# Expert sequence of a two-layer decoder: transposed blocks in banks 4 and 5, later waits for scatters, and another grouping of the last small item

### What does this kernel compute?

```python
def swiglu(h, w_gu, w_down, d_ff):
    gu = h @ w_gu
    return (jax.nn.silu(gu[..., :d_ff]) * gu[..., d_ff:]) @ w_down

def moe_swiglu(h, w_router, w_gu, w_down):
    logits = (h @ w_router).astype(jnp.float32)
    top_v, top_i = lax.top_k(logits, TOP_K)            # 2 of 8 experts per row
    gates = jax.nn.softmax(top_v, axis=-1)
    combine = jnp.sum(jax.nn.one_hot(top_i, N_EXPERTS) * gates[..., None], axis=-2)
    out = jnp.zeros(h.shape, jnp.float32)
    for e in range(N_EXPERTS):
        out = out + combine[..., e:e + 1] * swiglu(h, w_gu[e], w_down[e], D_FF_EXPERT)
    return out
```

### What was edited?

Three things change. The first five blocks of each large item (`EARLY`) leave `TURNS` and are written to banks 4 and 5 in turn, with two signals of their own (`t_turned` by PE, `t_free` by DVE); PE's first down tile of a large item waits until the fifth has been read, and the first two blocks of a later large item wait for the eviction of the one before it. The other turns are renumbered, 71 in place of 91. In POOL's queue the wait for a large item's scatter moves three tiles on, a small item's second scatter (with the wait for the first) three tiles on and the wait for the second six. The third small item's down groups become 4, 4, 3, 3 in place of 3, 3, 3, 3, 2: it ends at tile 284 and no longer at 289, so nine tiles of L3 follow it in place of four.

```diff
--- before.py
+++ after.py
@@ -456,7 +456,7 @@
         LARGE = [[(True, l, k) for k in g] for l in range(MANY)
                  for g in [range(4 * j, 4 * j + 4) for j in range(7)] + [range(28, 33), range(33, 38), range(38, 42)]]
         SMALL = []
-        for k_, sizes in enumerate(((3, 3, 2, 2, 2, 2), (3, 3, 2, 2, 2, 2), (3, 3, 3, 3, 2))):
+        for k_, sizes in enumerate(((3, 3, 2, 2, 2, 2), (3, 3, 2, 2, 2, 2), (4, 4, 3, 3))):
             a_ = 0
             for size in (4,) * 7 + sizes:
                 SMALL.append([(False, k_, k) for k in range(a_, a_ + size)])
@@ -488,6 +488,8 @@
                 for c, later in uses:
                     TURNS.append((AT[False, k_, 4 * j + 3] + later, "U", k_, c))
         TURNS.sort(key=lambda use: use[0])
+        EARLY = [(use[0], use[2], use[3]) for use in TURNS if use[1] == "T" and use[3] < 5]
+        TURNS = [use for use in TURNS if use[1] != "T" or use[3] >= 5]
         USE = {use[1:]: u for u, use in enumerate(TURNS)}
         PU = len(TURNS)
 
@@ -549,7 +551,7 @@
         AGAIN = {"last_of": ("ssx_clear", 1), "last_1": ("xtr", IT), "last_2": ("x_tr", DT), "last_mm": ("la", IT),
                  "total": ("th_ready", IT),
                  "free6": ("yg_ready", IT), "free7": ("y_done", IT), "s_raw": ("ce_ready", IT), "s_first": ("m_ready", IT),
-                 "s_half": ("el_ready", IT), "e_few": ("z_ready", IT), "few_ok": ("gated", IT), "few_cur": ("yg1", IT),
+                 "s_half": ("el_ready", IT), "t_free": ("z_ready", IT), "t_turned": ("gated", IT), "few_cur": ("yg1", IT),
                  "few_idx": ("y_mm", IT), "few_x1": ("dt_abs", 1)}
 
         def again(name, n):
@@ -789,20 +791,27 @@
                         gather_few()
                 if s_ in ends:
                     many, x = ends[s_]
-                    nth = NTH[many, x]
-                    scatters = nth + sum(1 for y in ENDS[:nth] if not y[0])
-                    pool.wait_ge(S("e_y"), 2 * nth + 4)
+                    pool.wait_ge(S("e_y"), 2 * NTH[many, x] + 4)
                     if many:
                         pool.wait_ge(S("cur_ready"), x + 1)
                         add(yt, sidx[:, 0:1])
                     else:
                         pool.wait_ge(*again("few_cur", x + 1))
                         add(yt[0:FEW, :], sidx2[0:FEW, 0:1])
-                        scatters += 1
-                        pool.wait_ge(S("summed"), 16 * scatters)
-                        add(yt[FEW:CAP, :], sidx2[0:FEW, 0:1])
-                    pool.wait_ge(S("summed"), 16 * scatters + 16)
-                    pool.nop().then_inc(S("sum_ok"), 1)
+                for late, first in ((3, True), (6, False)):
+                    if s_ - late in ends:
+                        many, x = ends[s_ - late]
+                        nth = NTH[many, x]
+                        scatters = nth + sum(1 for y in ENDS[:nth] if not y[0])
+                        if many and first:
+                            pool.wait_ge(S("summed"), 16 * scatters + 16)
+                            pool.nop().then_inc(S("sum_ok"), 1)
+                        elif not many and first:
+                            pool.wait_ge(S("summed"), 16 * scatters + 16)
+                            add(yt[FEW:CAP, :], sidx2[0:FEW, 0:1])
+                        elif not many:
+                            pool.wait_ge(S("summed"), 16 * scatters + 32)
+                            pool.nop().then_inc(S("sum_ok"), 1)
                 many, x, k = TILES[s_ - 1] if s_ else (False, 0, 0)
                 if many and k in (7, 11, 15, 19, 23):
                     j, gated, up, silu = {7: (0, 0, uc, 4), 11: (1, 1, uc, 5), 15: (2, 0, uc2, 7), 19: (3, 1, uc, 9), 23: (4, 0, uc2, 11)}[k]
@@ -1160,6 +1169,11 @@
                 act.wait_ge(S(f"w{q}"), landed_)
                 act.wait_ge(S("w_used"), s_ + AHEAD + 1)
                 act.activation(first_half(ND + n, 0, SLOT), raw_w[:, q, :], ACT.Copy).then_inc(S("part1"), 1)
+                for at_, x, k in EARLY:
+                    if at_ + 1 == s_:
+                        act.wait_ge(*again("t_turned", 5 * x + k + 1))
+                        act.activation(hEh[:, 4 * k:4 * k + 4, :].rearrange("p m c -> p (m c)"), psum[4 + k % 2][:, :],
+                                       ACT.Copy).then_inc(S("m1"), 1)
                 for u, (at_, what, x, k) in enumerate(TURNS):
                     if at_ + 1 == s_:
                         if what == "GS":
@@ -1686,6 +1700,20 @@
                     ins = tr(psum[bank][:, CAP * k:CAP * k + CAP], xg2[:, P * m:P * m + P], ident[:, :])
                 ins.then_inc(S("m_mm"), 1)
 
+            def turn_early(at_):
+
+                for after, x, k in EARLY:
+                    if after != at_:
+                        continue
+                    pe.wait_ge(S("e_h"), 7 * x + k + 1)
+                    if k >= 2:
+                        pe.wait_ge(*again("t_free", 5 * x + k - 1))
+                    elif x:
+                        pe.wait_ge(S("e_y"), 2 * NTH[True, x - 1] + 4)
+                    for b in range(4):
+                        ins = tr(psum[4 + k % 2][:, P * b:P * b + P], hx[:, k % 2, P * b:P * b + P], ident[:, :])
+                    ins.then_inc(signal("t_turned"), 1)
+
             def turn_of(at_):
 
                 for u, (after, what, x, k) in enumerate(TURNS):
@@ -1732,6 +1760,7 @@
                 if many and t == 0 and 1 <= j <= 6:
                     pe.wait_ge(S("e_silu"), 12 * x + 2 * j)
                 if many and e_t == 28:
+                    pe.wait_ge(*again("t_free", 5 * x + 5))
                     pe.wait_ge(S("e_y"), 2 * NTH[True, x - 1] + 4 if x else 2)
                 if not many and e_t == 0:
                     for half in range(2):
@@ -1745,7 +1774,9 @@
                     k = 2 * t + kk
                     kf = 2 * (e_t - 28) + kk
                     if e_t >= 28 and kf % 4 == 0:
-                        if many:
+                        if many and kf < 20:
+                            pe.wait_ge(*again("t_free", 5 * x + kf // 4 + 1))
+                        elif many:
                             pe.wait_ge(*freed_by(USE["T", x, kf // 4]))
                         else:
                             pe.wait_ge(*again("s_half", 7 * x + kf // 4 + 1))
@@ -1771,6 +1802,7 @@
                             mm(out[:, :], x1, w[0][:, kk, c], start=first, stop=False)
                             ins = mm(out[0:FEW, :], x2, w[1][:, kk, c], start=False, stop=False)
                 ins.then_inc(S("w_used"), 1)
+                turn_early(s_)
                 turn_of(s_)
 
             free = {6: again("free6", FIRST6 + -(-PU // 2) - MANY * USES // 2), 7: again("free7", FIRST7 + PU // 2 - MANY * USES // 2)}
@@ -2604,6 +2636,12 @@
                         dve.wait_ge(S("e_h"), 7 * x + 5)
                         product(5, es[:, 1, :], psum[0][:, :], 12)
                         product(6, es[:, 2, :], psum[1][:, :], 12)
+                for at_, x, k in EARLY:
+                    if at_ + 1 == s_:
+                        dve.wait_ge(S("m1"), 9 * x + 2 + k + 1)
+                        tt(hEl[:, 4 * k:4 * k + 4, :].rearrange("p m c -> p (m c)"), psum[4 + k % 2][:, :],
+                           hEh[:, 4 * k:4 * k + 4, :].rearrange("p m c -> p (m c)").bitcast(F32),
+                           ALU.subtract).then_inc(signal("t_free"), 1)
                 for at_, what, x, k in TURNS:
                     u = USE[what, x, k]
                     if what == "IDXL" and at_ + 2 == s_:
```

### What did one profiled run look like?

One profiled execution on the slowest core, in us unless ns is written; L12 is line 12 of the kernel. 1 busy time (PEld: TensorE's weight loads), 2 busy tenths in 40 slices (PEclk: granted clock), 3 DMA queues, 4 the chain that ended last, 5 costly groups with the idle time before them and its releaser, 6 DMA issues.

```text
span 1678.6 us, 23931 instructions
## 1 busy us (share of the span) xinstructions
PE 1562.1 (93%) x9089; PEld 1316.3 (78%) x9089; DVE 1345.1 (80%) x1728; ACT 1109.7 (66%) x1189; POOL 183.6 (11%) x139
## 2 busy tenths in 40 slices
PE   6999979999998999789999998999999999998996
PEld 5888869999997989667777776777777777776884
DVE  5798985767667665588888897988999898997997
ACT  5554544566664544378777787778888787786775
POOL 1011100112110000011111121101311021101000
PEclk9999989999999999899999999999999999998998
DMA  5576757599994454389999999999999999999995
GB/s 169 165 176 158 188 145 204 131 291 276 259 327 160 151 151 127 106 321 400 377 375 359 399 409 370 357 381 393 409 410 400 380 409 362 398 409 352 373 356 213
DMA packets 264247, 495.05 MB, mean 295 GB/s; under 512 B 11351, under 2 KB 168279, under 8 KB 263826
## 3 DMA queue, kind: packets, MB, share of 16 engines
q1 hardware_dynamic: 249936, 456.91, 75.5%
q0 software_dynamic: 8544, 30.03, 7.7%
q10 hardware_dynamic: 5652, 6.59, 1.2%
HBM read 476.38 MB, written 17.31 MB: 294 GB/s over the span
## 4 chain that ended last, share of the span: by engine, by line
PE 60%; DVE 18%; DMA 11%; ACT 6%; issue 4%; POOL 0%; DVEq 0%; ACTq 0%; SPq 0%; POOLq 0%
PE bank L1764 7%; PE bank L1765 7%; PE bank L1766 7%; DVE raw_r L2569 6%; PE bank L1316 6%; PE bank L1317 6%; PE bank L1318 6%; PE bank L1771 4%; PE bank L1772 4%; DMA raw_w<-in_moe_w_down_dram 3%; DMA raw_w<-in_moe_w_gu_dram 3%; DMA sum_d<-moe,sidx 2%; ACT part L433 2%; DVE part L440 2%; DVE raw_r L440 2%
## 5 line engine op out<-in xcount | busy, mean ns | idle before, releaser
L2569 DVE TENSOR_TENSOR raw_r<-raw_w,part 128x2048 fp32r<-128x2048 f32 x294 | 671.7, 2313 | 89.5 <-ACT part L1162 86.1
L1162 ACT ACTIVATE part<-raw_w 128x2048 fp32r<-128x2048 f32 x294 | 559.4, 1917 | 117.1 <-DMA raw_w<-in_moe_w_gu_dram 57.8
L1316 PE MATMUL bank<-ah,part 128*128 128x264 f32 x928 | 274.6, 296 | 9.7 <-DVE xT L2183 4.9
L1318 PE MATMUL bank<-al,part 128*128 128x264 f32 x928 | 266.1, 287 | 0.0
L1316 PEld LDWEIGHTS bank<-ah,part 128*128 128x128 f32 x928 | 178.5, 192 | 15.3 <-issue 7.5
L1764 PE MATMUL bank<-part,xh 128*128 128x512 f32 x448 | 183.3, 409 | 6.8 <-DVE raw_r L2569 3.8
L440 DVE TENSOR_TENSOR raw_r<-raw_w,part 128x2048 fp32r<-128x2048 f32 (+1 forms) x65 | 137.2, 2125 | 62.0 <-ACT part L433 61.6
L1765 PE MATMUL bank<-raw_r,xh 128*128 128x512 f32 x448 | 178.3, 398 | 0.0
L1766 PE MATMUL bank<-part,xl 128*128 128x512 f32 x448 | 178.0, 397 | 0.0
L1318 PEld LDWEIGHTS bank<-al,part 128*128 128x128 f32 x928 | 177.6, 191 | 0.0
L1317 PE MATMUL bank<-ah,raw_r 128*128 128x264 f32 x608 | 174.6, 287 | 0.0
(11 more groups left out here) (494 smaller groups left out, 3128.8 us busy)
## 6 DMA issues: line engine op xcount, KB each, us to landing
raw_w<-in_moe_w_gu_dram SPq DMA_DIRECT2D x227, 1024.0 KB, 8.6
raw_w<-in_moe_w_down_dram SPq DMA_DIRECT2D x112, 1024.0 KB, 8.2
raw_w<-in_ffn_w_gu_dram SPq DMA_DIRECT2D x44, 512.0 KB, 7.4
raw_w<-in_ssd_w_in_dram SPq DMA_DIRECT2D x20, 1024.0 KB, 5.4
raw_w<-in_sgu_w_in_dram SPq DMA_DIRECT2D x16, 1024.0 KB, 6.3
raw_w<-in_ffn_w_down_dram SPq DMA_DIRECT2D x16, 704.0 KB, 7.9
raw_w<-in_state_ssm_dram SPq DMA_DIRECT2D x16, 512.0 KB, 6.8
raw_w<-in_ssd_w_out_dram SPq DMA_DIRECT2D x8, 1024.0 KB, 5.5
```

Of the source, the lines that this page charges most:

```text
L1162: act.activation(first_half(ND + n, 0, SLOT), raw_w[:, q, :], ACT.Copy).then_inc(S("part1"), 1)
L1316: mm(out, w[0], x[0], start=start, stop=False)
L1318: return mm(out, w[0], x[1], start=False, stop=stop)
L2569: tt(second_half(ND + n, 0, SLOT), raw_w[:, q, :], first_half(ND + n, 0, SLOT).bitcast(F32), ALU.subtract).then_inc(S("part2"), 1)
```

### How fast was the old version?

| what | value |
|---|---|
| time, median of 3 runs (lowest to highest) | 1685.79 (1680.36 to 1688.19) |
| the profiled execution's own time | 1681.52 |
| its span, first to last instruction | 1678.6 |
| PE busy, share of the span | 93% |
| DVE busy | 80% |
| ACT busy | 66% |
| POOL busy | 11% |
| mean granted clock of TensorE | 0.974 |

### What was expected?

Weights were taken to pace the sequence where late, PE the loop. Terms 1.6 + 1.9 + 3.7 + 9.1 = 16.3 us off the profiled 1681.5 give 1665.2, plus 4.3 to the median: 1669.5; range 1660 to 1680.

### What happened to the run time?

The edit saved 1.2% of the run time.

The changed kernel took **1665.23** (1664.57 to 1667.69, 3 runs) beside 1685.79: ratio 0.9875, 95% interval 0.984 to 0.9911. Run again beside its parts it took 1664.84 against 1682.63 (0.9901, 0.9883 to 0.9919). The profiled execution took 1664.57, its span 1661.8, 16.8 less than before.

The account below looks back on a forecast made before the run.

Parts of the forecast that it names:

- What bounds the kernel: Unrolled sequence runs at the pace of the weights wherever they are late, the loop at PE's.
- B: POOL at 1012: L1's product no longer waits behind a scatter; PE gains 4.8 us, capped by the transfers' shortfall at 1.9.
- A: Bank turn at 826: U product after tile 37 no longer waits for hEl; PE gains 2.7 us, capped at 1.6.
- C: Bank turn at 1407: U product after tile 247 no longer waits; PE gains 4.1 us, transfers' shortfall 3.7, so 3.7.
- D: End of the sequence: ACT's 9.79 us wait before evicting L3 goes, less 0.7 for one more wait for weights: 9.1 us.
- Zero costs: Later releases of L0 to L2, ACT and DVE order, and the first down tile's wait for block 4 cost 0.
- Weights set all but the end: Rival: shortfalls in the sequence are made up later anyway, only the end's 9.1 us counts: 1676.7 us; chance 0.15.
- The blocks do not unlock A and C: Rival: another wait replaces the two bank waits, leaving 11.0 us of gain: 1674.8 us; chance 0.07.
- the end is not freed: Rival: slow scatters use up the 3.5 us margin before L3's eviction, the end gains nothing: 1678.6 us; chance 0.07.
- the loop runs dry: Rival: without the stall the loop starts with weights just landed and takes 140.3 us: 1686.9 us in all; chance 0.05.
- the third rival: The rival that the end of the sequence is not freed: 1678.6 us, chance 0.07; gave the range's high end, 1680.

Follow-up runs that it names:

- run 10: The kernel before, unchanged, profiled a second time: one execution, 1693.48 us, its sequence 817.5 us.
- run 2: The kernel before with only POOL's later waits for the scatters: 1680.83 us, ratio 0.9992 (0.9978 to 1.0007).
- run 1: The kernel before with only the five blocks of each large item moved to banks 4 and 5: 1674.43 us against 1682.63, ratio 0.9950.

### Why was the prediction right?

The median, 1665.2, lies 4.3 below the forecast's 1669.5 and in its range. The mechanisms came out as told; two terms were too small, and the sum owes its fit in part to luck. Step by step:

**What bounds the kernel.** Right in the reading of two limits side by side, too strong in "at the pace of the weights wherever they are late". With half the bytes the kernel before gained 29 us, of which 5.9 lie in the stretch B and 8.1 in the loop, where the scatters were what was late; about 14 more lie elsewhere in the sequence, and the waits for `hEl` didn't move. Late weights were one limit among three.

**A and C: mechanism right, the cap of A too small.** Blocks in banks 4 and 5 took the two waits away, alone and in the whole. The prediction let PE keep the shortfall of the transfers, 1.6 at A and 3.7 at C. C measured 3.6 to 4.1 by its stretch, A 3.0, and the part alone gave 8.4 (5.4 to 11.4) where the two terms make 5.3. The step that failed is the shortfall of A, summed over the five lowest slices against 410; the later slices of that view at 279 to 344 and at 246 and 270 were left out. Over the stretch around each stall, before and then changed:

```profile
826.00:846.00 20.00, 19.06 (x92) 14.94 (x93) 14.99 (x10) 16.41 (x15) 2.77 (x2) 1.00 0.94 353
1009.00:1045.00 36.00, 31.18 (x135) 22.75 (x134) 27.46 (x16) 27.65 (x24) 6.01 (x3) 0.95 0.98 370
1404.00:1434.00 30.00, 27.56 (x128) 21.61 (x127) 23.38 (x14) 23.16 (x21) 1.99 (x2) 0.94 0.90 344
```

```profile
826.00:846.00 20.00, 20.00 (x95) 15.53 (x95) 17.93 (x10) 18.06 (x16) 2.76 (x2) 1.00 1.03 409
1009.00:1045.00 36.00, 33.84 (x159) 25.42 (x158) 32.05 (x18) 30.46 (x24) 8.10 (x3) 1.00 1.03 406
1404.00:1434.00 30.00, 30.00 (x145) 23.15 (x144) 26.25 (x16) 25.18 (x23) 6.95 (x5) 1.00 1.00 384
```

At 826 the transfers moved 353 GB/s over 20 us and now 409: 20 x (1 - 353/409) = 2.7 us, which is PE's own 2.7 and not 1.6. At 1009 it is 36 x (1 - 370/406) = 3.2 where 1.9 was taken; at 1404, 30 x (1 - 344/384) = 3.1 where 3.7 was. The rates 409, 406 and 384 are the changed kernel's, known only afterwards; against 410, which the prediction took as full, the three come to 2.8, 3.5 and 4.8. And with half the bytes A gave 3.0 and C 4.0 as well. So the dip was no cap at A; PE's whole share (2.7 and 4.1) was the term to take at both. What PE loses to the clock behind such a stall is less sure than the prediction had it: behind the stall A it was nothing in the first profile of the kernel before and 1.5 in the second (run 10), and behind the stall C it was 1.5 in both of them and nothing in run 2, where the same stall stands.

**B: 1.9, not refuted, perhaps too small.** The run of this part alone gives 1.3 (between 1.2 slower and 3.7 faster), its removal costs 1 to 6. Between pairs of kernels that differ by it the stretch is 1.2 to 4.2 shorter (51.0 to 46.8, 51.0 to 48.3, 49.4 to 46.8 or 48.2). From before to changed, the stall's tile (108) is 3.3 shorter and the next one, where the clock no longer falls, 1.5; tiles 114 and 123 give back 0.6 and 0.9. In the two kernels with 49.4 the clock did not fall behind the same wait: tile 109 takes 3.7 there and 5.2 before. The mechanism is as told: product behind issue, no wait of PE for POOL.

**D: 9.1, the trace says 8.4.** The loop's term of 9.8 measured 9.7. Against it stood 0.7 for one more wait at a small tile, and nothing for the moved scatters, with 2.6 as the other end. The last tiles take 85.2 to 85.7 with the old groups and 86.5 to 87.1 with the new (whole transfers), 0.8 to 1.9 more. The scatters (1501 to 1517) are not the cause: they fall into the last nine tiles of L3, and these take 26.1 in both kernels, each within 0.01 of what it took before. What is longer is s2's tile 31, by 0.9: it is now the fourth small tile in a row, and PE waits behind it for a split (changed kernel):

```profile
1436.67 0.47 PE L1795 MATMUL bank<-part,xh 128*128 128x512 f32 x1 [0.72 <-DVE raw_r L2601]
```

So the 0.7 was right in size and in place. Its reason was not: with half transfers the same tile is 0.9 longer too, so it is not late weights; DVE makes four splits in a row in 9.45 us there, 2.4 each, where PE takes 1.87 for a small tile. The Trainium skill, "DMA: Bandwidth & Descriptors", section "Issuing engines are not separate DMA queues", says that transfers run on the same 16 DMA engines and interleave, whichever engine started them. The trace agrees that they share: the scatter takes 6.6 us from issue to product with half transfers and 9.3 with whole ones. PE felt none of it behind s2, as the prediction took it, and not the 2.6 of its other end.

**Zero costs.** No first down tile waits for `hEl`, and no later release shows as a wait.

**The rivals.** "Weights set all but the end" fell with run 1: 5.4 to 11.4 us without the end. The share of 1.01 over 199 us, which spoke for it, hides 30 us at 0.90 (the line of 1404 above), and those were to be had. "The blocks do not unlock A and C" fell with the waits in run 1, "the end is not freed" with the loop of 122.5, and "the loop runs dry" with PE busy 106.03 of 107.

**The sum.** 16.3 was forecast; the stretches add up to 19.3, with A 1.4 and B 2.3 over their terms and the end 0.6 under its own. That the span fell by only 16.8, so near the forecast, is luck: the sequence began 1.5 later and 1.0 went behind the loop. The profiled execution was forecast at 1665.2 and took 1664.57. The median's 4.3 under the forecast has another source: the prediction added 4.3 for the step from the profiled execution to the median, as in the kernel before, and here that step is 0.7. In the prediction's range, the high end with the third rival comes to 1681 (1678.6 and 2.4), not 1680.

### What carries over to other kernels?

Where two limits lie side by side, don't cap the gain of a removed stall by the dip that the eye finds in the transfers: count PE's own time, and cap it, if at all, by the rate over the whole stretch until the queue is full again, set against the full rate. That rule was made after the fact, from three stalls. Leave the clock behind a stall out of the sure part of the sum: the same stall had it in one profile and not in another. Turns that alternate over two banks put every slow reader in the way of the next fast one; a bank that stands free in that phase is worth looking for, and here two such moves paid clear of the noise and a third probably. To learn whether a wait comes from late data, halve the data: here that cleared one pair of stalls and left the other as it was.

### What was not expected of the hardware?

A small item's second scatter and the product behind it took 9.3 us among full weight transfers and 6.6 among halved ones, with the same bytes of its own. Among thirteen profiles the sequence began between 714.9 and 723.6, though nothing ahead of it differed, and the work behind the loop took 17.8 in four of them and 18.6 to 19.5 in the others, whatever the kernel; what sets these was not tried. Nor was it tried what decides whether the clock falls behind a stall: after waits of 2.69 and 2.70 us at the same place it stayed at 1.00 in one execution and came to 0.61 in the next tile of another (run 10).
